# mLSTM stage of a hybrid encoder layer: VectorE's head sums moved behind the next state update, and one low part of the output weights moved ahead of the denominators

### What is the reference?

```python
qk  = einsum('bhjd,bhsd->bhjs', qb, kb) * w
num = inter[..., None] * einsum('bhjd,bhde->bhje', qb, C) + einsum('bhjs,bhse->bhje', qk, vb)
den = inter * einsum('bhjd,bhd->bhj', qb, n) + sum(qk, axis=-1)
h   = num / maximum(abs(den), exp(-m_j))[..., None]
C_new = decay[..., None, None] * C + einsum('bhs,bhsd,bhse->bhde', wk, kb, vb)
...
h = h_fwd + h_bwd
h = h * rsqrt(mean(h * h, axis=-1, keepdims=True) + EPS)
```

### What was edited?

Only VectorE's order is changed. The head sums of units U-1 and U, which stood behind the denominators of odd u, move to the next (even) unit, behind its state update and its `weigh`: those of units 8 and 9 to u = 10, of 10 and 11 to u = 12, of 12 and 13 to u = 14, and of 14 and 15 to u = 0 of the next head. The last pair stays behind the last denominators. `out_low(0)` moves within u = 13 of the last head from the end to ahead of the denominators. No instruction is added or taken away, and the other engines' programs are the same.

```diff
                 if U + 2 < MLU:
                     weigh(U + 2)
+                if u % 2 == 0 and (u > 8 or h and u == 0):
+                    head_sum(U - 2)
+                    head_sum(U - 1)
+                if h == MLH - 1 and u == 13:
+                    out_low(0)
                 if u % 2:
                     denominators(U)
-                    if u >= 8:
-                        head_sum(U - 1)
-                        head_sum(U)
+                if U == MLU - 1:
+                    head_sum(U - 1)
+                    head_sum(U)
...
                 if h and 4 <= u < 8:
                     gate_even(h - 1, 2 * (u - 4))
-                if h == MLH - 1 and u == 13:
-                    out_low(0)
```

### What did one profiled run look like?

The page is one execution under the profiler, slowest core; times in us unless marked ns, Lnnn a source line. Parts: engine busy times, 40 slices in busy tenths (PEclk is TensorE's granted clock), DMA queues, the critical chain, the costliest instruction groups (busy, mean ns, idle before and its releaser), DMA issues.

```text
span 2648.1 us, 33497 instructions
## 1 busy us (share of the span) xinstructions
PE 2606.5 (98%) x12165; PEld 2151.4 (81%) x12165; DVE 2152.6 (81%) x2706; ACT 1509.1 (57%) x1765; POOL 606.3 (23%) x862
## 2 busy tenths in 40 slices
PE   9999999999999999999999999999999999999996
PEld 7888888887888888878878878888888888888884
DVE  6775776479888866866666899999999999999987
ACT  6433221122232256873344478888888888888776
POOL 1432111221111153840113312121111121211002
PEclk9999999999999999999999999999999999999998
DMA  9688876899999978525677699999999999999998
GB/s 357 250 280 306 290 254 231 277 338 368 409 382 385 348 223 279 178 68 200 211 244 264 257 372 382 412 411 408 403 405 403 403 403 403 405 404 404 400 400 366
DMA packets 232228, 872.57 MB, mean 330 GB/s; under 512 B 28022, under 2 KB 53125, under 8 KB 176397
## 3 DMA queue, kind: packets, MB, share of 16 engines
q1 hardware_dynamic: 184800, 705.04, 68.9%
q0 software_dynamic: 47264, 165.40, 17.8%
HBM read 747.83 MB, written 125.08 MB: 330 GB/s over the span
## 4 chain that ended last, share of the span: by engine, by line
PE 87%; DVE 4%; DMA 4%; issue 2%; ACT 2%; POOL 1%; SPq 1%; POOLq 0%; DVEq 0%; ACTq 0%
PE ps L3585 24%; PE ps L3194 5%; PE ps L3193 5%; PE ps L3195 5%; PE ps L3189 4%; PE ps L3190 4%; PE ps L3191 4%; PE ps L3619 4%; PE ps L3618 4%; PE ps L3617 4%; PE ps L3423 4%; PE ps L3424 4%; PE ps L3425 4%; PE ps L3244 2%; PE ps L3132 2%
## 5 line engine op out<-in xcount | busy, mean ns | idle before, releaser
L3021 DVE SCALAR_TENSOR_TENSOR elo<-eraw,mixg,ehi 128x2048 fp32r<-128x2048 f32 x256 | 597.9, 2348 | 48.7 <-ACT ehi L2013 47.8
L2013 ACT ACTIVATE ehi<-eraw,mixg 128x2048 fp32r<-128x2048 f32 x256 | 512.8, 2012 | 126.7 <-PE ps L3585 87.0
L1621 ACT ACTIVATE whi<-raw 128x1024 fp32r<-128x1024 f32 x159 | 168.6, 1060 | 570.6 <-DVE raw L2127 256.9
L3585 PE MATMUL ps<-ehi,xh 128*128 128x512 f32 x960 | 375.5, 391 | 1.2 <-DVE elo L3021 1.1
L3585 PE MATMUL ps<-elo,xh 128*128 128x512 f32 x960 | 373.9, 390 | 0.0
L2132 DVE TENSOR_TENSOR wlo<-raw,whi 128x1024 fp32r<-128x1024 f32 x159 | 194.4, 1223 | 147.4 <-ACT whi L1621 146.7
L3024 DVE TENSOR_TENSOR elo<-eraw,ehi 128x2048 fp32r<-128x2048 f32 x128 | 293.2, 2312 | 15.8 <-ACT ehi L2015 13.1
L2015 ACT ACTIVATE ehi<-eraw 128x2048 fp32r<-128x2048 f32 x128 | 243.8, 1919 | 60.1 <-PE ps L3619 34.9
L3585 PE MATMUL ps<-ehi,xl 128*128 128x512 f32 x960 | 256.6, 389 | 0.0
L3585 PEld LDWEIGHTS ps<-ehi,xh 128*128 128x128 f32 x960 | 180.3, 188 | 39.3 <-DVE elo L3021 2.3
L3585 PEld LDWEIGHTS ps<-ehi,xl 128*128 128x128 f32 x960 | 180.2, 188 | 37.5
(11 more groups left out here) (522 smaller groups left out, 5824.9 us busy)
## 6 DMA issues: line engine op xcount, KB each, us to landing
eraw<-in_w_gate_up SPq DMA_DIRECT2D x256, 1024.0 KB, 9.6
raw<-in_w_stream SPq DMA_DIRECT2D x271, 512.0 KB, 6.8
eraw<-in_w_down SPq DMA_DIRECT2D x128, 1024.0 KB, 10.7
wsum<-in_w_stream SPq DMA_DIRECT2D x64, 256.0 KB, 6.6
scr_w_sums<-wsum POOLq DMA_DIRECT2D x16, 1024.0 KB, 9.6
scr_x<-oxs POOLq DMA_DIRECT2D x64, 256.0 KB, 4.0
oraw<-scr_w_sums SPq DMA_DIRECT2D x64, 256.0 KB, 2.7
xt<-in_xT SPq DMA_DIRECT2D x48, 256.0 KB, 4.3
```

Source lines behind the costliest of these rows:

```text
L2013: act.activation(ehi[:, p % ERING, :], raw_, ACT.Copy, scale=mixg[:, k:k + 1]).then_inc(S["e_hi"], 1)
L3021: dve.scalar_tensor_tensor(out=elo[:, p % ERING, :], in0=raw_, scalar=mixg[:, k:k + 1], in1=ehi[:, p % ERING, :].bitcast(F32), op0=ALU.mul ...
L3585: last = pe.matmul(gu_bank(e, c), a[:, k, :], w[:, p % ERING, c * BW:(c + 1) * BW], start=(k == 0 and a is hi and w is ehi), stop=(k == KD ...
```

### What were the times without the change?

| what | value |
|---|---|
| median of 3 runs | 2651.27 us (2650.52 to 2651.44) |
| the profiled execution | 2649.89 us, its span 2648.1 us |
| mean granted clock of TensorE | 0.996 of full |
| TensorE busy | 2606.5 us (98%) |
| VectorE busy | 2152.6 us (81%) |
| ScalarE busy | 1509.1 us (57%) |
| GpSimd busy | 606.3 us (23%) |
| mLSTM stage | about 1055 to 1157 us of the span |

### Did it help?

About level: a run takes 0.3% more time than it did.

The changed kernel takes 2657.96 us in the median of 9 runs (2655.46 to 2661.44), the kernel before 2650.94 beside it (9 runs, 2649.61 to 2651.44). The ratio is 1.003, with a 95% interval of 1.0021 to 1.0038: slower by 7.0 us, where +6.97 had been worked out. In a second set of runs it was 2657.74 against 2650.07, ratio 1.0031 (1.0018 to 1.0043), +7.7.

A forecast was written before the change was run, and what follows sets the result against it. TensorE, busy 98% of the span, was taken as the bound; delays of 3.24 + 2.55 + 1.18 = 6.97 us gave a forecast of 2658.2 us on the median's scale, range 2650.5 to 2661.

The forecast's parts named there:

- four signs: ScalarE's head-sum waits over 9.2 us; third units 2.4, 3.2, 5.8 late; low-part waits over 1 us; output products from 1163.
- the ring: ScalarE's squares wait for VectorE's later sums and delay evictions VectorE needs before its next sums; chance 0.60 as the forecast.
- Head 2 to 3: Boundary between these heads: sum 46 ends later, so the load of U = 50 comes 2.55 us later.
- Head 0 to 1: Boundary between these heads: later sums and squares delay the load of U = 18 by 2.39 us.
- The wait in head 1: TensorE's existing 1.31 us wait, behind a DMA-fed query scaling, takes up all but 1.03 us of the earlier delay.
- Head 1 to 2: Boundary between these heads: the load of U = 34 comes 3.24 us late, the carried 1.03 included.
- The end of head 3: Output products 1.18 us later if GpSimd's scaling stretches VectorE's low part, 0.73 without stretching.
- ScalarE isn't on the path: Rival, chance 0.15: ScalarE's waits are shiftable idle time, only the end's -0.39 is left; 2650.9 us.
- The DMA resets more: Rival, chance 0.11: the wait in head 1 absorbs the first boundary, leaving 2.55 + 1.18; 2655.0 us.
- Early updates: Rival, chance 0.04: sooner state updates remove nearly all of TensorE's 7.25 us idle time in the stage; 2645 us.
- The clock drops: Rival, chance 0.10: sparse TensorE work at the first boundary lowers its clock, losing 1.7 us more; 2659.9 us.

The follow-up runs named there:

- squares_later: The changed kernel with ScalarE's pairs of squares also moved one unit later, behind its evictions; 2650.41 us, ratio 1.0004 to the kernel before.
- late_8_to_11: The changed kernel with only the sums of units 8 to 11 of each head late, 12 to 15 at their old place; 2655.97 us, ratio 1.0022.
- second profile of after: The changed kernel, unaltered, run and profiled again; median 2657.74 us against 2650.07, ratio 1.0031; the profiled execution took 2657.51 us.
- late_12_to_15: The changed kernel with only the sums of units 12 to 15 of each head late, 8 to 11 at their old place; 2650.02 us, ratio 0.9999.
- scaling_later: The changed kernel with GpSimd's two attention-output scalings in the last head moved four units on, away from low part 4; one run, 2656.93 us.
- filled: The changed kernel with ten unneeded small TensorE products added behind units 15 and 17; 2658.44 us, ratio 1.0028.

### Why was the prediction right?

**The mechanism.** Its four signs are there: ScalarE's wait at 17.9, third units 3.11, 3.74 and 6.25 us late (2.4, 3.2 and 5.8 forecast), low parts waiting 1.55 us for the mix eviction, output products at 1163.20. What is more than a coincidence of sizes: squares_later leaves VectorE's late sums and takes the ring away, and the time lost goes with it. What the working didn't have is that the late evictions hold TensorE before the third units as well (late_8_to_11); it put the whole loss there.

**Head 2 to 3.** Forecast +2.55, measured 2.51 (3.74 to 6.25). Sum 40 to low part 3 takes 2.81 us, as worked out, and sum 40 to the load of U = 50 12.21 (12.24 to its product) against 12.28. That this is so close is in part luck, as two steps between are off by more and nearly cancel: from low part 3 to the end of sum 42 it is 2.50 instead of 2.84, as its weighing took 0.38 us and not 0.54 as at the old place and the rest stood closer together, and from the end of the score eviction to the end of sum 44 it is 0.98 instead of 0.77, as weighing 48 began 0.09 behind the eviction and took 0.49, where the working had nothing and 0.29.

**Head 0 to 1** is the term that was mis-sized: +2.39 forecast, +3.11 measured. The working let weighings last 0.29 us. Two of them lay beside GpSimd's query scalings. VectorE and GpSimd there, second profile of after:

```profile
1072.87 0.54 DVE L2576 TENSOR_TENSOR qkw<-st,wexp 128x128 f32<-128x128 f32 x1 [0.68 <-POOL wexp L1360]
...
1077.62 0.48 DVE L2576 TENSOR_TENSOR qkw<-st,wexp 128x128 f32<-128x128 f32 x1 [2.20 <-ACT st L1784]
1078.03 0.86 DVE L2611 SCALAR_TENSOR_TENSOR mh<-ps,rden,mh 128x256 f32<-128x256 f32 x2
```
```profile
1072.80 0.92 POOL L1369 TENSOR_TENSOR qs<-qs,mq 128x128 f32<-128x128 f32 x2
...
1077.09 0.87 POOL L1369 TENSOR_TENSOR qs<-qs,mq 128x128 f32<-128x128 f32 x2
```

The first ran 0.25 us longer than worked out. By the second (weighing 16) the boundary was 0.59 behind the working (1077.62 + 0.31 against 1077.34), as it waited 2.20 us for ScalarE; its own 0.48, which stood in the earlier trace rows already, made it 0.71 at sum 12 (1078.03 + 0.31 against 1077.63), and so 0.72 at U = 18. The 0.59 can be followed in ScalarE's first score eviction, before and in the second profile of after:

```profile
1075.73 0.58 ACT L1784 ACTIVATE st<-ps 128x512 f32<-128x512 f32 x1
```
```profile
1076.96 0.58 ACT L1784 ACTIVATE st<-ps 128x512 f32<-128x512 f32 x1
```

Counted from unit 2 it is 1.54 us late, where the working had ScalarE 1.03 late: sum 8 came 0.83 late (1069.52 against 1069.00) instead of 0.6, and the first weighing's 0.25 stood ahead of sum 10. The other 0.08 is the hand-over from the end of the eviction to the weighing, which the working put at nothing. The stretching beside GpSimd was priced in head 3 and not looked for in head 0; that GpSimd makes these weighings longer is read from the rows, and no run here moved those scalings.

**The wait in head 1.** Forecast: the transfer behind GpSimd's last scaling is issued 1.03 us late and holds TensorE to +1.03, while TensorE by itself would be at +0.91. SP's issue of the next head's transfers, before and in the second profile of after:

```profile
1078.65 0.33 SPq L920 DMA_DIRECT2D mq<-scr_conv  x1
```
```profile
1079.88 0.33 SPq L920 DMA_DIRECT2D mq<-scr_conv  x1
```

Against unit 2 that is 1.54 late: the 1.03 was short by what ScalarE's score eviction was, as the mask ahead of the last scaling waits for ScalarE. But TensorE's +1.54 at U = 28 is not the transfer's doing in this profile: GpSimd's scaling doesn't wait for it there.

```profile
1094.34 0.92 POOL L1369 TENSOR_TENSOR qs<-qs,mq 128x128 f32<-128x128 f32 x2
```

It is what is left of 3.12 (the lag at U = 27) once idle time of 1.58 us is used up; late_12_to_15, whose issue isn't late (-0.01), loses the same 1.58 (1.57 to -0.01). In other executions the transfer does bind, as forecast. In late_8_to_11 the issue is 1.53 late, the scaling waits for it, and the lag at U = 28 is 1.67. In scaling_later, whose order is the same as after's up to there, the issue is 1.54 late and the lag 1.97:

```profile
1097.07 0.86 POOL L1369 TENSOR_TENSOR qs<-qs,mq 128x128 f32<-128x128 f32 x2 [2.88 <-DMA qs<-scr_q_rows]
```
```profile
1096.57 0.87 POOL L1369 TENSOR_TENSOR qs<-qs,mq 128x128 f32<-128x128 f32 x2 [1.00 <-DMA qs<-scr_q_rows]
```

In filled, too, the issue is 1.54 late, and the scaling waits 1.45 us and begins later still: the lag is 2.44. The two candidates lie so close that it differs from execution to execution which of them binds. So the first boundary costs 1.54 to 1.97 where the clock holds and no products are added, not 1.03. Head 1 to 2 then adds 2.20 (1.54 to 3.74), by the working 2.21 (1.03 to 3.24): the cumulative +3.24 was short by the first boundary alone.

**The end of head 3.** +1.18 forecast, 1.13 measured, with the low part stretched to 1.35; without stretching +0.73 and 0.77. Both ends were priced from the right rows, and the choice between them was right.

**Sum.** 6.97 against 7.39 in the second profile, the difference being the first boundary's 0.51 less small change. By medians it is 7.0 and 7.7. That the first of these meets 6.97 to 0.05 us is luck: its interval reaches from 5.6 to 10.1.

**The rivals.** "ScalarE isn't on the path" fails by squares_later: only ScalarE's order differs, and with it the time falls by some 7 us. "The DMA resets more" fails, as U = 28 is still 1.54 late. "Early updates" fails: TensorE's idle time in the stage's window grew from 7.25 to 10.03 us. "The clock drops" happened in one profile of this order out of three (after, its second profile and scaling_later), as an extra of 1.48 where 1.7 was forecast; filled shows that the loss doesn't need it.

### What carries over to other kernels?

Where two engines with queues in order feed each other, moving a producer on one queue means moving its consumer on the other by as much; else the consumer blocks what stands behind it, and if the first engine needs that before it reaches the producer, the wait closes to a ring in which both engines' steps add up. To price it, walk the two queues crosswise with durations from the trace: here three of the four totals came out to 0.05 us, though single steps were off by up to 0.34 and cancelled, and the fourth was 0.72 short. So before moving an instruction with two SBUF inputs, look at what GpSimd does at the new place.

### What did the hardware show that was not expected?

- TensorE's clock isn't settled by what TensorE did just before. With 1.20 us of work in 3 us, and each product within 0.02 us of its place relative to the others, the granted clock went to 0.59 in one execution and stayed at 1.00 in two others. What decides it stays open; no run here tells it.
- VectorE beside GpSimd: a 128x512 low part took 1.35 us beside a scaling and 0.81 without it, a 128x128 weighing 1.08 and 0.34. The Trainium skill ("SBUF — State Buffer", section "Who interferes with whom") says that such a pair lock each other out while either runs, and these rows agree: the scalings end at 1152.86 and 1154.59, and VectorE's two only behind them, at 1153.00 and 1155.13. Head sums, which read a PSUM operand, took 0.86 to 0.88 for two throughout.
- Executions of kernels that are the same up to the mLSTM stage began it up to 3.5 us apart (unit 2 from 0.31 early to 3.18 late against before). A difference of 1 us between two spans says nothing; lags counted from a unit inside the stage agreed to 0.02 us at U = 18 between after, its second profile, filled and scaling_later.
